# Norm sums of four heads at once in array tiles, and the query norm moved into the exponential

**Trace summary.** The page is one execution under the profiler, slowest core; times in us unless marked ns, Lnnn a source line. Parts: engine busy times, 40 slices in busy tenths (PEclk is TensorE's granted clock), DMA queues, the critical chain, the costliest instruction groups (busy, mean ns, idle before and its releaser), DMA issues.

```text
span 1942.1 us, 31601 instructions
## 1 busy us (share of the span) xinstructions
PE 1873.1 (96%) x12127; PEld 1617.9 (83%) x12127; DVE 1359.6 (70%) x1984; ACT 946.8 (49%) x1481; POOL 0.2 (0%) x4
## 2 busy tenths in 40 slices
PE   5999999999999899999999999999999979999997
PEld 3777777776767799999999999999997967777786
DVE  5789999985766676667666666676765753337797
ACT  3325765653325454455445454455545443335685
POOL 0000000000000000000000000000000000000000
PEclk7999999999989999999999999999999979999999
DMA  9857997985311166666665466665545445779895
GB/s 326 236 175 233 301 280 228 289 262 157 103 43 44 49 184 180 197 176 185 180 200 168 127 172 179 188 178 160 160 134 158 138 141 208 287 274 331 310 348 201
DMA packets 516380, 383.08 MB, mean 197 GB/s; under 512 B 13825, under 2 KB 473994, under 8 KB 516130
## 3 DMA queue, kind: packets, MB, share of 16 engines
q1 hardware_dynamic: 515744, 381.12, 63.3%
q10 hardware_dynamic: 514, 0.30, 0.1%
HBM read 380.32 MB, written 1.05 MB: 196 GB/s over the span
## 4 chain that ended last, share of the span: by engine, by line
PE 86%; DVE 5%; ACT 3%; DMA 2%; SPq 1%; issue 1%; DVEq 0%; ACTq 0%
PE ps L2439 17%; PE ps L2441 17%; PE ps L2440 17%; PE ps L3121 3%; PE ps L3123 3%; PE ps L3122 3%; PE ps L2452 2%; PE ps L2453 2%; PE ps L2454 2%; PE ps L3151 2%; PE ps L3149 2%; PE ps L3150 2%; PE ps L3137 1%; DVE lo L1510 1%; ACT hi L991 1%
## 5 line engine op out<-in xcount | busy, mean ns | idle before, releaser
L2439 PE MATMUL ps<-nhi,hi 128*128 128x258 f32 (+2 forms) x1920 | 590.1, 307 | 0.3 <-DVE lo L1510 0.3
L2441 PE MATMUL ps<-nhi,lo 128*128 128x258 f32 (+2 forms) x1920 | 587.6, 306 | 0.0
L2440 PE MATMUL ps<-nlo,hi 128*128 128x258 f32 (+2 forms) x1920 | 585.7, 305 | 0.0
L1510 DVE TENSOR_TENSOR lo<-raw,hi 128x1024 fp32r<-128x1024 f32 (+2 forms) x388 | 460.6, 1189 | 115.1 <-ACT hi L991 114.7
L991 ACT ACTIVATE hi<-raw 128x1024 fp32r<-128x1024 f32 (+2 forms) x388 | 395.4, 1024 | 247.8 <-PE ps L2441 190.3
L2439 PEld LDWEIGHTS ps<-nhi,hi 128*128 128x128 f32 x1920 | 364.1, 190 | 34.7 <-issue 16.2
L2441 PEld LDWEIGHTS ps<-nhi,lo 128*128 128x128 f32 x1920 | 363.4, 189 | 16.8
L2440 PEld LDWEIGHTS ps<-nlo,hi 128*128 128x128 f32 x1920 | 363.3, 189 | 16.1
L2439 PE MATMUL ps<-hhi,hi 128*128 128x256 f32 (+1 forms) x576 | 177.2, 308 | 0.0
L2440 PE MATMUL ps<-hlo,hi 128*128 128x256 f32 (+1 forms) x576 | 176.5, 306 | 0.0
L2441 PE MATMUL ps<-hhi,lo 128*128 128x256 f32 (+1 forms) x576 | 176.5, 306 | 0.0
(11 more groups left out here) (428 smaller groups left out, 3030.1 us busy)
## 6 DMA issues: line engine op xcount, KB each, us to landing
raw<-in_ffn_w_gu SPq DMA_DIRECT2D x176, 512.0 KB, 4.7
modw<-in_w_mod SPq DMA_DIRECT2D x56, 1024.0 KB, 7.5
raw<-in_ffn_w_d SPq DMA_DIRECT2D x64, 512.0 KB, 4.4
raw<-in_w_in SPq DMA_DIRECT2D x36, 512.0 KB, 4.0
raw<-in_w_exp_gate SPq DMA_DIRECT2D x36, 512.0 KB, 5.7
raw_more<-in_w_exp_up SPq DMA_DIRECT2D x36, 512.0 KB, 5.2
mod_early<-in_w_mod SPq DMA_DIRECT2D x16, 1024.0 KB, 10.1
raw<-in_w_exp_down SPq DMA_DIRECT2D x32, 512.0 KB, 6.9
```

The lines of the kernel that those rows point to most:

```text
L1510: v.tensor_tensor(lo[:, s], raw[:, s], hi[:, s].bitcast(F32), ALU.subtract).then_inc(lo_ready, 1)
L2439: pe.matmul(bank(u, T), w_hi(u, k), h_, start=(k == 0), stop=False)
L2440: pe.matmul(bank(u, T), w_hi(u, k), l_, start=False, stop=False)
L2441: ins = pe.matmul(bank(u, T), w_lo(u, k), h_, start=False, stop=(k == nk - 1))
```

**Timings so far.**

| | before |
|---|---|
| measured time, median | 1948.81 us |
| profiled execution, own time | 1944.2 us |
| its span | 1942.1 us |
| TensorE products busy | 1873.1 us (96%) |
| VectorE busy | 1359.6 us (70%) |
| ScalarE busy | 946.8 us (49%) |
| chain that ended last | PE 86%, DVE 5%, ACT 3%, DMA 2% |

**Task.**

```python
q, k, v = split_qkv(hx, w_qkv)
q = apply_axial_rope(rms_norm(q, q_g), cos, sin)
k = apply_axial_rope(rms_norm(k, k_g), cos, sin)
qy, ky, vy = split_qkv(hy, w_qkv)
ky = rms_norm(ky, k_g)
keys = jnp.concatenate([ky, k], axis=1)
...
s = jnp.einsum('bqhcd,bkhcd->bhcqk', q, k)
p = jax.nn.softmax(s * (1.0 / math.sqrt(HEAD_DIM)), axis=-1)
a = p[:, :, 0] - lam * p[:, :, 1]
o = jnp.einsum('bhqk,bkhe->bqhe', a, v)
```

**Change tried.**

- Key sums: one head still is one product with 512 columns, but four heads go to four column tiles of 32 columns, so four heads land on the four quarters of one bank's partitions (`k_sums`).
- Key spreads: each of four heads reads 32 partitions of its own row tile and fills a bank of its own (`k_spread`).
- Query sums: squares are the weights and two columns of ones the moving part, so that the sums stand as columns, one for each half of a head, tokens on the partitions (`q_sums`).
- The query norm is no longer spread or multiplied in: the inverse root, with the 1/8 of the scores in it, is the per-partition scale of the exponential, and multiplies the row maximum.
- Value pieces: six instead of ten stand before the softmax (the sixth between the first two scores); the four others go to steps 8 to 11, steps that had one and now have two. One of the two copies of the first eight pieces and the first two weight splits, which stood before the softmax, go into its steps 1 and 2.

```diff
 HALF_BLOCKS = 4 * 4 * 2
-V_FIRST = 10
-V_LATER = (2,) * 8 + (1,) * 6 + (0, 0)
-QK_AT = {1: (0, 1), 2: (2, 3), 3: (4, 5), 4: (6, 7)}
-KEEP_AT = {1: (1, 0), 3: (1, 1), 5: (2, 0), 7: (2, 1), 10: (3, 0), 14: (3, 1)}
-V_SPLIT_AT = {3: (1, 0), 4: (1, 1), 7: (2, 0), 8: (2, 1), 14: (3, 0), 15: (3, 1)}
+V_FIRST = 6
+V_LATER = (2,) * 12 + (1, 1, 0, 0)
+KEEP_AT = {1: (0, 1), 3: (1, 0), 5: (1, 1), 7: (2, 0), 9: (2, 1), 11: (3, 0), 14: (3, 1)}
+V_SPLIT_AT = {1: (0, 0), 2: (0, 1), 5: (1, 0), 6: (1, 1), 9: (2, 0), 10: (2, 1), 14: (3, 0), 15: (3, 1)}
+TILES = 4
+TILE = P // TILES
+K_BATCHES = HEADS // TILES
+K_SPREAD_BANK = ((5, 2, 3, 6), (5, 2, 3, 7))
 EARLY_HEADS = 6
 Z_AT = (0, 9, 17, 26)
 SOFT_AT = (1, 10, 19, 27)
...
     put("keep", np.concatenate([before, np.ones((P, P)), before], 1))
     put("first", np.tile(np.array([4.0, 3.0, 2.0, 1.0]), (P, 1)))
-    halves = np.zeros((P, HEADS, 2 * HEADS))
+    half_sums = np.zeros((P, K_BATCHES, TILE))
+    half_rows = np.zeros((TILES, TILE, K_BATCHES, P))
     heads = np.zeros((P, HEADS, HEADS))
     for h in range(HEADS):
-        halves[i, h, 2 * h + i // 64] = 1.0
         heads[:, h, h] = 1.0
-    put("half_sums", halves.reshape(P, -1))
+    for b in range(K_BATCHES):
+        half_sums[i, b, 2 * b + i // 64] = 1.0
+        half_rows[:, 2 * b + i // 64, b, i] = 1.0
+    put("half_sums", half_sums.reshape(P, -1))
     put("head_sums", heads.reshape(P, -1))
     t = np.arange(SEQ)
     freq16 = (np.float32(10000.0) ** (-(np.arange(16, dtype=np.float32) / 16))).astype(np.float32)
...
             return 2 if h < EARLY_HEADS else 4 + h - EARLY_HEADS
+        def q_scale(n):
+            at = BOTH + 2 * HEADS * (n % 2) + 2 * (n // 2)
+            return tq[:, at:at + 2]
         def unit_cols(x, n):
             return x[:, 2 * (n % 2):2 * (n % 2) + 2]
...
+            def k_root():
+                act.wait_ge(S["qk_var"], 2)
+                nc.scalar.activation(tq[:, 0:BOTH], tr[:, 0:BOTH], ACT.Sqrt).then_inc(S["qk_rstd"], 1)
+            def q_root():
+                act.wait_ge(S["qk_var"], 4)
+                nc.scalar.activation(tq[:, BOTH:BOTH + 4 * HEADS], tr[:, BOTH:BOTH + 4 * HEADS], ACT.Sqrt, scale=1.0 / 64).then_inc(S["qk_rstd"], 1)
             def q_side(c):
                 if c == 1:
-                    qk_root(0)
-                qk_square(HEADS + c)
-            plain("k", side=qk_square)
+                    k_root()
+                q_square(c)
+            plain("k", side=k_square)
             plain("q", side=q_side)
-            qk_root(1)
+            q_root()
             act.wait_ge(S["lam"], 1)
             nc.scalar.activation(lams[:, 2:4], lams[:, 0:2], ACT.Exp).then_inc(S["lam"], 1)
...
             def split_after(c, u):
                 split_hi(ph["v"][0] + c // 2 + 1, 2 * (c % 2) + u, KD)
-            for half in range(2):
-                keep_v(0, half)
-            for u in range(2):
-                split_after(0, u)
+            keep_v(0, 0)
+            act.wait_ge(S["qk_rstd"], 2)
             def exps(n):
...
                 for c in range(2):
                     ti = 2 * (n % 2) + c
                     nc.scalar.activation(ee[:, ti * BOTH:(ti + 1) * BOTH], bank(4 + ti), ACT.Exp, bias=mx[:, ti:ti + 1],
-                                         scale=0.125, accum_out=rsum[:, ti:ti + 1]).then_inc(S["exp_done"], 1)
+                                         scale=q_scale(n)[:, c:c + 1], accum_out=rsum[:, ti:ti + 1]).then_inc(S["exp_done"], 1)
             def turned_copy(n):
...
             for i, name in enumerate(("q_g", "k_g")):
                 v.tensor_scalar(rotg[:, i * P:(i + 1) * P], const("rot16"), col(name), None, ALU.mult)
-            def qk_inverse(i):
-                x = slice(0, BOTH) if i == 0 else slice(BOTH, QKW)
-                dve.wait_ge(S["qk_summed"], HEADS * (i + 1))
-                v.tensor_scalar(tq[0:2 * HEADS, x], bank(5 - i, BOTH if i == 0 else SEQ, parts=slice(0, 2 * HEADS)), 1.0 / 64, EPS, ALU.mult, ALU.add).then_inc(S["qk_var"], 1)
-                dve.wait_ge(S["qk_var"], 2 * i + 1)
-                v.reciprocal(tr[0:2 * HEADS, x], tq[0:2 * HEADS, x]).then_inc(S["qk_var"], 1)
+            def k_inverse():
+                dve.wait_ge(S["qk_summed"], K_BATCHES)
+                v.tensor_scalar(tq[:, 0:BOTH], bank(5), 1.0 / 64, EPS, ALU.mult, ALU.add).then_inc(S["qk_var"], 1)
+                dve.wait_ge(S["qk_var"], 1)
+                v.reciprocal(tr[:, 0:BOTH], tq[:, 0:BOTH]).then_inc(S["qk_var"], 1)
+            def q_inverse():
+                x = slice(BOTH, BOTH + 4 * HEADS)
+                dve.wait_ge(S["qk_summed"], K_BATCHES + HEADS)
+                v.tensor_scalar(tq[:, x], bank(4, 4 * HEADS), 1.0 / 64, EPS, ALU.mult, ALU.add).then_inc(S["qk_var"], 1)
+                dve.wait_ge(S["qk_var"], 3)
+                v.reciprocal(tr[:, x], tq[:, x]).then_inc(S["qk_var"], 1)
             def qk_rope(h):
...
             def q_side(c):
                 if c == 0:
-                    qk_inverse(0)
+                    k_inverse()
                 else:
                     qk_rope(c - 1)
             plain("q", keep(lambda c: qk[:, bass.ds(c * QKW, SEQ)], SEQ), side=q_side)
-            qk_inverse(1)
             qk_rope(HEADS - 1)
+            q_inverse()
             dve.wait_ge(S["in_lam"], 80)
             lam2 = lamv[:, :].rearrange("p (a b n) -> p a b n", a=2, b=2)
             link(v.tensor_tensor(lamt[:, :].rearrange("p (a n) -> p a n", a=2), lam2[:, :, 0, :], lam2[:, :, 1, :], ALU.mult))
             v.reduce_sum(lams[:, 0:2], lamt[:, :].rearrange("p (a n) -> p a n", a=2), AX_X).then_inc(S["lam"], 1)
-            def qk_head(h):
-                q_ = qk[:, h * QKW:h * QKW + SEQ]
+            def k_head(h):
                 kc = qk[:, h * QKW + SEQ:h * QKW + 2 * SEQ]
                 kx = qk[:, h * QKW + 2 * SEQ:(h + 1) * QKW]
-                b = 2 + 4 * (h % 2)
+                b = K_SPREAD_BANK[h // TILES][h % TILES]
                 dve.wait_ge(S["qk_ss"], h + 1)
                 dve.wait_ge(S["qk_roped"], h + 1)
-                v.tensor_tensor(q_, q_, bank(b + 1, SEQ), ALU.mult)
                 v.tensor_tensor(kx, kx, bank(b, SEQ, SEQ), ALU.mult)
                 v.scalar_tensor_tensor(out=kc, in0=kc, scalar=col("k_g"), in1=bank(b, SEQ), op0=ALU.mult, op1=ALU.mult).then_inc(S["qk_done"], 1)
...
                 split_lo(ph["v"][0] + c // 2 + 1, 2 * (c % 2) + u, KD)
             for h in range(HEADS):
-                qk_head(h)
-            for u in range(2):
-                split_after(0, u)
+                k_head(h)
             dve.wait_ge(S["lam"], 2)
             link(v.tensor_tensor(lams[:, 4:5], lams[:, 3:4], lams[:, 2:3], ALU.subtract))
...
                     dve.wait_ge(S["exp_done"], 2 * n - 2)
                 b = score_bank(n)
                 link(v.reduce_max(unit_cols(gqk4, n), ps[:, 512 * b:512 * (b + 2)].rearrange("p (c n) -> p c n", c=2), AX_X))
-                v.tensor_scalar(unit_cols(mx, n), unit_cols(gqk4, n), -0.125, None, ALU.mult).then_inc(S["max_done"], 1)
+                v.scalar_tensor_tensor(out=unit_cols(mx, n), in0=unit_cols(gqk4, n), scalar=-1.0, in1=q_scale(n), op0=ALU.mult, op1=ALU.mult).then_inc(S["max_done"], 1)
             def weights(n):
...
                 v.tensor_tensor(chunk(nlo, h, part=slice(0, SEQ)), oT[:, h * SEQ:(h + 1) * SEQ], chunk(nhi, h, part=slice(0, SEQ)).bitcast(F32), ALU.subtract).then_inc(S["on_lo"], 1)
             last = 2 * HEADS - 1
+            dve.wait_ge(S["qk_rstd"], 2)
             rows_max(0)
             rows_max(1)
             for n in range(2 * HEADS):
...
                     turn(LATE_ROWS)
             turn(LATE_ROWS + 1)
-            def qk_sum(n):
-                h = n % HEADS
-                pe.wait_ge(S["qk_sq"], n + 1)
-                w = const("half_sums")[:, 2 * HEADS * h:2 * HEADS * (h + 1)]
-                if n < HEADS:
-                    o, x = bank(5, parts=slice(0, 2 * HEADS)), sq[:, (h % 2) * BOTH:(h % 2 + 1) * BOTH]
-                else:
-                    o, x = bank(4, SEQ, parts=slice(0, 2 * HEADS)), sq[:, (h % 2) * BOTH:(h % 2) * BOTH + SEQ]
-                pe.matmul(o, w, x, start=(h == 0), stop=(h == HEADS - 1)).then_inc(S["qk_summed"], 1)
+            def k_sums(b):
+                pe.wait_ge(S["qk_sq"], TILES * (b + 1))
+                w = const("half_sums")[:, b * TILE:(b + 1) * TILE]
+                for g in range(TILES):
+                    ins = pe.matmul(bank(5, parts=slice(g * TILE, (g + 1) * TILE)), w, k_sq[:, g * BOTH:(g + 1) * BOTH], start=(b == 0), stop=(b == K_BATCHES - 1))
+                ins.then_inc(S["qk_summed"], 1)
+            def q_sums(h):
+                pe.wait_ge(S["qk_sq"], HEADS + h + 1)
+                g = h % TILES
+                for q in range(2):
+                    ins = pe.matmul(bank(4, 2, 2 * HEADS * q + 2 * h), k_sq[:, g * BOTH + q * P:g * BOTH + (q + 1) * P], const("half_sums")[:, 0:2], start=True, stop=True)
```

(81 more changed lines are left out.)

**Predicted.** TensorE was taken as the limit from the first key sum to the softmax start. Products saving 14 to 17 us, plus 2 to 5 us at the softmax start, less perhaps 1 to 2 us, gave 1932 us, between 1924 and 1941.

**Effect.** Faster: a run takes 1.4% less time than it did.

The changed kernel takes 1918.95 us (median of four runs, 1917.82 to 1920.54) against 1947.97 us for the kernel before (four runs, 1942.43 to 1949.18): a ratio of 0.9862, 95% interval 0.9846 to 0.9878. The two profiled executions took 1920.54 and 1944.2 us, 23.7 us apart; the 29.0 us between the medians are wider, since the profiled execution was among the faster ones of the kernel before. The traces can explain the 23.7 us only.

A forecast was written before the change was run, and what follows sets the result against it.

The forecast's parts named there:

- the main mechanism: First key sum to softmax start: TensorE sets the time, so fewer sum and spread products save about 17 us.
- key sums in tiles: Key phase: sums of four heads side by side on TensorE, 8.1 us down to about 2 us.
- query sums as columns: Query phase: 32 weight loads with two columns each, put at the 4.8 us they replace, so nothing saved.
- spreads: tiles for keys, none for queries: Before the softmax: key spreads from 8.5 to about 2 us, query spreads of 4.8 us gone.
- overlap taken off for busy time: Key and query phases: adjacent TensorE groups overlap a little in busy time, so about 17 us becomes 14 to 17.
- half clock and wait before the softmax: Softmax start: much of TensorE's 1.8 us hole closes and stretches at clock 0.50 and 0.56 shrink, 2 to 5 us saved.
- value pieces and splits inside the softmax: Softmax steps: moved pieces win nothing on TensorE, and splits between steps perhaps lose 1 to 2 us.
- The danger that I named: Query phase: two-column sums halve TensorE's clock, 30 us lost against 17 won, about 1962 us; slower given 0.05.
- the scale in the exponential: Softmax: the query norm applied as the exponential's scale was claimed to cost nothing.

**Why the prediction was wrong: the size of three terms.**

I had forecast 1932 us, between 1924 and 1941, and the kernel took 1918.95 us: the direction and the main mechanism were right, the gain too small. I had 17 us; the two profiled executions are 23.7 us apart, and the ratio of 0.9862 (0.9846 to 0.9878) stands for 24 to 30 us. So the terms can explain about 7 us of the miss; the other 5 us lie between the medians and the profiled executions. Terms, in us saved, by the two traces:

| step | forecast | measured |
|---|---|---|
| key sums in tiles | 6.1 | 6.5 |
| query sums as columns | 0 | 2.3 |
| spreads: tiles for keys, none for queries | 11.3 | 8.8 |
| overlap taken off for busy time | 0 to -3 | in the lines above |
| half clock and wait before the softmax | 2 to 5 | 5.0 + 1.2 |
| value pieces and splits inside the softmax | -1 to -2 | +0.8, with all that the lines above leave over |
| after attention | 0 | -1.5 |
| sum | 14 to 21, given as 17 | 23.1 |

Three terms were too small: the start of the softmax, the query sums and the move of the value pieces. The spreads were too large by 2.5 us, which the allowance for overlap covers.

**Main cause, as forecast: TensorE was the limit, and the norm's products left its path.** Between the start of the key phase and the first value piece, the traces save 90.6 - 81.8 = 8.8 us; from there to the last softmax step 15.8 us. Of these, 17.6 us are products: key sums 6.5, query sums 2.3, spreads 8.8 (four times 2.8 us before, twice 1.14 us after). With the array tiles taken back and all else of the change kept, the kernel took 1932.15 us, 0.9934 of the kernel before: half of the gain is gone. The three parts, each taken by itself, nearly add up to the whole 1.38% of the time: the query part put alone into the kernel before gained 0.42%, the array tiles taken back cost 0.72%, the value pieces and splits put back 0.17%, 1.31% together. Without tiles a batch of four key sums takes 3.54 us against 1.00 us in tiles, and four spreads 3.63 against 1.14 us. By the Trainium skill ("TensorE: Matmul & The Clock Gate", Part 3, Measured speedup vs the span model) four row tiles of 32 rows, with 512 columns, were measured at 3.07 times. The trace agrees: 3.63 / 1.14 = 3.2 against products over 16 rows, and 3.43 / 1.14 = 3.0 against products over 128 rows.

**The step that failed: the start of the softmax, put at 2 to 5 us for the clock and the wait together.** I had expected the stretches at half clock around the wait for the first exponential to shrink as that wait closed. It did close, 1.8 us, and a new wait of 0.6 us of the second batch of spreads for VectorE came up, 1.2 us net; but the clock gave 5.0 us. I had looked only at the half clock near the wait; the profile showed 0.87 of the clock over the whole 38.8 us between the first value piece and the first transposition, and 1.00 after the change. The clock's two levels are 2.4 and 1.2 GHz; it had fallen to the lower three times, for about 1.7 us of loss each. With the spreads of the kernel before widened from 16 to 128 rows, and nothing else changed, the first two falls were gone, and the kernel took 0.9985 of its time (0.9976 to 0.9995). So those two were due to products that read few rows, not to gaps: TensorE was busy 2.00 of 2.00 us as the clock fell. Not every group of them brought a fall: of four groups of spreads the second and the fourth did. Why few rows lower the clock no run shows. The third stayed; it followed a wait of 3.0 us for the first exponential. In the changed kernel neither cause is left: four 32-row products stand side by side, and nothing waits for the first exponential. With 128-row spreads one after the other in the changed kernel the clock stayed at 1.00 and the stretch grew by 3.8 us of products (1922.87 us), while 16-row ones brought 3.4 us of half clock back (1932.15 us, with the sums out of their tiles too).

**The query sums were put at what they replaced.** I took 32 weight loads with two columns each as equal to the old 4.8 us. In the chain a head's sums fall from 0.54 to 0.34 us, and a slab of the query phase with its side work from 4.42 to 4.13 us: 2.3 us. The danger that I named, that such nearly empty products halve the clock through the query phase, did not come; the clock was 1.00.

**I took off 1 to 2 us for splits that now stand inside the softmax.** No such loss shows: between the transpositions of the first and the last step but one, 65.3 us with 20 value pieces before stand against 69.8 us with 24 after, 4.5 us for four more pieces. TensorE's busy time grows by 5.7 us there; its idle time falls from 3.3 to 2.2 us, so the pieces fill gaps of the softmax. With pieces and splits put back in their old places, the wait for the first exponential came back (1.4 us) and the way to the last step grew by 2.2 us; the times (1921.28 us) can't resolve that. So by the traces the move is a small gain, not a cost.

**I put the scale in the exponential at nothing.** It isn't: an exponential took 686 ns before and 778 ns with the per-partition scale, 3 us of ScalarE over 32 of them. TensorE waits for none of them at the start of the changed kernel's softmax, so this is not what made the forecast wrong.

What stays open: the medians are 29.0 us apart and the profiled executions 23.7. The kernel before ranged over 6.7 us there; in the rounds of the experiments its median was 1944.22 us (9 executions) and 1943.68 us (17), against which the gain would be about 25 us. In those rounds the longer executions went with a lower mean granted clock (0.985 in the shortest, 1939.76 us; 0.980 in the longest, 1948.71 us), but where in the kernel that time goes no trace shows. Nor does any show where the changed kernel loses 1.5 us after attention.

**What to carry to other kernels.**

Before a prediction, read the granted clock over the whole stretch that a change rewrites, not beside one wait: time at half clock inside busy stretches is gained when the products that caused it go. Products that fill a quarter of the array or less are worth issuing four next to each other in tiles of their own; here that cut four of them from 3.5 to 1.0 us. And count what a freed TensorE runs into: the wait for the first exponential, 1.8 us, grew to 3.0 us once the spreads ahead of it ran at full clock, and it was gone only with the two weight splits moved out of VectorE's way to the first maximum (with splits and value pieces back, 1.4 us).

**What was not expected of the hardware.**

The granted clock fell to 0.50 while TensorE was busy without a gap, after products that read 16 of 128 partitions, and did not fall when the same products read 128 (592 ns a pass instead of 613). Products with 16 output columns, the key sums before, ran at a granted clock of 1.00. Waits of 1.8, 3.0 and 3.2 us were followed by half clock in three kernels (the 1.8 us one also came soon after 16-row products), one of 1.4 us in another was not. An exponential over 128x512 took 686 ns with one scale for all partitions and 778 ns with a scale for each.
